# The last pass of merge and feed-forward as two streams of 320 columns, with five weight slots

## What was changed

Pass 3 is cut into two groups of columns, g = 0 (0 to 320) and g = 1 (320 to 640). A step does one group, and its semaphore counts are kept by group. A list `order` gives the sequence of (step, group) that all engines follow. The sample columns of the attention output lie in the same tile as the prompt columns, so that a group is one stretch of columns. The weight slots of pass 3 are five. Row loads, the stores of the first residual sum and the stores of the result are made by group. Passes 0 to 2 keep one group of 512.

```diff
-        ot = [sb(esp, f"ot{i}", [128, 4, 512], BF16) for i in range(2)]
-        ots = sb(esp, "ots", [128, 4, 128], BF16)
+        ot = [sb(esp, f"ot{i}", [128, 4, 640], BF16) for i in range(2)]
+        ots = ot[1][:, :, 512:640]
...
-            def cols(self, p):
-                return [(0, 512)] if p < 3 else [(0, 512), (512, 128)]
+            def cols(self, p, g):
+                return (0, 512) if p < 3 else ((0, 320), (320, 640))[g]
+
+            def last(self, p):
+                return 0 if p < 3 else 1
...
                 w = B.ws[B.slot(p, 4 + i // 4)]
-                for ci, (c0, n) in enumerate(cols):
-                    ps = take(("u", p, i, ci), a_relu, (p, i, ci))
-                    for kc in range(8):
-                        w0_ = (i % 4 * 8 + kc) * 128
-                        ins = T.matmul(ps[:, 0:n], lhsT=w[:, w0_:w0_ + 128], rhs=B.mx[:, kc, c0:c0 + n],
-                                       start=kc == 0, stop=kc == 7)
-                    ins.then_inc(p_up.h, p_up.up((p, i, ci)))
+                ps = take(("u", p, i, g), a_relu, (p, i, g))
+                for kc in range(8):
+                    w0_ = (i % 4 * 8 + kc) * 128
+                    ins = T.matmul(ps[:, 0:n], lhsT=w[:, w0_:w0_ + 128], rhs=B.mx[:, kc, c0:c1], start=kc == 0, stop=kc == 7)
+                ins.then_inc(p_up.h, p_up.up((p, i, g)))
...
             if kind == "n" and i % 2 == 1:
-                Y.wait_ge(v_x1.h, v_x1.at((p, i)))
-                Y.dma_start(out=X1_d[p, :, i - 1:i + 1, 0:B.width(p)], in_=B.ym[:, i - 1:i + 1, 0:B.width(p)]).then_inc(
-                    d_x1s.h, d_x1s.up((p, i), 16))
+                sync_x1(B, p, i, g)
                 if i < 5:
-                    sync_rows(B, p, "n", i // 2 + 2)
+                    sync_rows(B, p, "n", i // 2 + 2, g)
+                elif not last:
+                    sync_rows(B, p, "n", i // 2 - 2, g + 1)
...
-        B2 = Post(es3, "t", 640, 4, [3])
+        B2 = Post(es3, "t", 640, 5, [3])
+        order = [((w, mt), g) for mt in range(8) for g in range(2) for w in ("y", "z")]
+        order += [(("x", i), 0) for i in range(8)] + [(("x", i), 1) for i in range(3)] + [(("s1", 0), 0)]
+        order += [(("n", i), 0) for i in range(8)] + [(("x", i), 1) for i in range(3, 8)] + [(("u", i), 0) for i in range(2)]
+        order += [(("s1", 0), 1), (("s2", 0), 0)] + [(("n", i), 1) for i in range(8)] + [(("u", i), 0) for i in range(2, 8)]
+        order += [(("u", i), 1) for i in range(8)] + [(("s2", 0), 1)]
+        order += [(("u", 4 * k + i), g) for k in range(2, 8) for g in range(2) for i in range(4)]
+        order += [(("d", 0, q), 0) for q in range(3)]
+        order += [(("d", k, q), g) for k in range(1, 8) for g, k in ((0, k), (1, k - 1)) for q in range(3)]
+        order += [(("s3", 0), 0)] + [(("d", 7, q), 1) for q in range(3)] + [(("f", i), 0) for i in range(8)]
+        order += [(("s3", 0), 1)] + [(("f", i), 1) for i in range(8)]
...
         def pe_passes():
-            for st in STEPS:
-                pe_post(B2, 3, st)
+            for st, g in order:
+                pe_post(B2, 3, st, g)
```

More of the change, by code:

```diff
@@ L1180, in before, with pe_post @@
                 return p - 1 if p - 1 in self.passes else None
-        def pe_post(B, p, st):
+        def pe_post(B, p, st, g=0):
             kind, i = st[0], st[1]
-            cols = B.cols(p)
-            last = len(cols) - 1
+            c0, c1 = B.cols(p, g)
+            n = c1 - c0
             if kind == "y" or kind == "z":
@@ L1194, in pe_post @@
                 w = B.ws[B.slot(p, s)]
-                for ci, (c0, n) in enumerate(cols):
[L1196 to L1202, removed]
+                ps = take((kind, p, i, g), v_yz, (kind, p, i, g))
+                for h in range(4):
+                    rhs = ot[p % 2][:, h, c0:c1] if kind == "y" else B.hg[:, h, c0:c1]
+                    ins = T.matmul(ps[:, 0:n], lhsT=w[:, (i * 4 + h) * 128:(i * 4 + h + 1) * 128], rhs=rhs,
+                                   start=h == 0, stop=h == 3)
+                ins.then_inc(p_yz.h, p_yz.up((kind, p, i, g)))
             elif kind == "x":
@@ L1206, in pe_post @@
                 if i == 0:
-                    T.wait_ge(v_mt.h, v_mt.at((p, 7)))
+                    T.wait_ge(v_mt.h, v_mt.at((p, 7, g)))
                 w = B.ws[B.slot(p, 2 + i // 4)]
-                for ci, (c0, n) in enumerate(cols):
-                    ps = take(("x", p, i, ci), a_mix, (p, i, ci))
-                    for kc in range(8):
-                        w0_ = (i % 4 * 8 + kc) * 128
-                        ins = T.matmul(ps[:, 0:n], lhsT=w[:, w0_:w0_ + 128], rhs=B.mx[:, kc, c0:c0 + n],
-                                       start=kc == 0, stop=kc == 7)
-                    ins.then_inc(p_mix.h, p_mix.up((p, i, ci)))
+                ps = take(("x", p, i, g), a_mix, (p, i, g))
@@ L1221, in pe_post @@
                 else:
[L1222 to L1230, removed]
+                    T.wait_ge(a_dsq.h, a_dsq.at((p, 7, g)))
@@ L1231, in pe_post @@
+                if kind == "s3":
+                    ps = take((kind, p, g), v_s3, (p, g))
+                else:
+                    ps = take((kind, p, g), a_sum, (kind, p, g))
+                for kc in range(8):
+                    ins = T.matmul(ps[:, 0:n], lhsT=ones[:], rhs=B.s8[:, kc, c0:c1], start=kc == 0, stop=kc == 7)
+                ins.then_inc(p_sum.h, p_sum.up((kind, p, g)))
             elif kind == "u":
@@ L1234, in pe_post @@
                 if i == 0:
-                    T.wait_ge(a_xg.h, a_xg.at((p, 7)))
+                    T.wait_ge(a_xg.h, a_xg.at((p, 7, g)))
                 w = B.ws[B.slot(p, 4 + i // 4)]
-                for ci, (c0, n) in enumerate(cols):
-                    ps = take(("u", p, i, ci), a_relu, (p, i, ci))
[L1239 to L1242, removed]
-                    ins.then_inc(p_up.h, p_up.up((p, i, ci)))
+                ps = take(("u", p, i, g), a_relu, (p, i, g))
+                for kc in range(8):
+                    w0_ = (i % 4 * 8 + kc) * 128
+                    ins = T.matmul(ps[:, 0:n], lhsT=w[:, w0_:w0_ + 128], rhs=B.mx[:, kc, c0:c1], start=kc == 0, stop=kc == 7)
+                ins.then_inc(p_up.h, p_up.up((p, i, g)))
             elif kind == "d":
@@ L1247, in pe_post, with act_post @@
                     B.wait_slot(p, 12 + i)
+                    take(("d", p, i, g), a_dsq, (p, i, g))
                 if i == 0:
-                    T.wait_ge(v_h.h, v_h.at((p, QD[q + 1] - 1)))
+                    T.wait_ge(v_h.h, v_h.at((p, QD[q + 1] - 1, g)))
                 w = B.ws[B.slot(p, 12 + i)]
[L1251 to L1260, removed]
+                ps = bank[place["d", p, i, g]]
+                for f in range(QD[q], QD[q + 1]):
+                    ins = T.matmul(ps[:, 0:n], lhsT=w[:, f * 128:(f + 1) * 128], rhs=B.hT[:, f, c0:c1],
+                                   start=f == 0, stop=f == 31)
+                ins.then_inc(p_dn.h, p_dn.up((p, i, q, g)))
+        def act_post(B, p, st, g=0):
             kind, i = st[0], st[1]
-            cols = B.cols(p)
-            W, b4 = B.width(p), B.before(p)
+            c0, c1 = B.cols(p, g)
+            n, b4 = c1 - c0, B.before(p)
             if kind == "x":
@@ L1266, in act_post @@
                     A.wait_ge(d_ys[i // 2].h, d_ys[i // 2].at((b4, i + 1)))
[L1267 to L1270, removed]
+                A.wait_ge(p_mix.h, p_mix.at((p, i, g)))
+                A.copy(out=B.ym[:, i, c0:c1], in_=bank[place["x", p, i, g]][:, 0:n]).then_inc(a_mix.h, a_mix.up((p, i, g)))
@@ L1271, in act_post @@
             elif kind == "s1":
                 if b4 is not None:
[L1273 to L1278, removed]
@@ L1279, in act_post @@
-                A.activation(out=B.ra[:, 0:W], in_=B.ra[:, 0:W], func=AF.Exp, scale=-0.5).then_inc(
-                    a_sum.h, a_sum.up(("ra", p)))
+                    A.wait_ge(v_x1.h, v_x1.at((b4, 7, 0)))
+                A.wait_ge(p_sum.h, p_sum.at(("s1", p, g)))
+                A.activation(out=B.ra[:, c0:c1], in_=bank[place["s1", p, g]][:, 0:n], func=AF.Ln, bias=c_eps4,
+                             scale=1.0 / D).then_inc(a_sum.h, a_sum.up(("s1", p, g)))
+                A.wait_ge(a_sum.h, a_sum.at(("s1", p, g)))
@@ L1281, in act_post @@
+                A.activation(out=B.ra[:, c0:c1], in_=B.ra[:, c0:c1], func=AF.Exp, scale=-0.5).then_inc(
+                    a_sum.h, a_sum.up(("ra", p, g)))
             elif kind == "n":
-                A.wait_ge(v_x1.h, v_x1.at((p, i)))
+                A.wait_ge(v_x1.h, v_x1.at((p, i, g)))
                 if i == 0:
[L1284 to L1287, removed]
@@ L1288, in act_post @@
-                A.activation(out=B.s8[:, i, 0:W], in_=B.ym[:, i, 0:W], func=AF.Square).then_inc(
-                    a_msq.h, a_msq.up(("n", p, i)))
+                    A.wait_ge(p_sum.h, p_sum.at(("s1", p, g)))
+                    A.wait_ge(p_mix.h, p_mix.at((p, 7, g)))
```

(192 more changed lines are left out.)

44 lines of the change are left out of this document (19 added, 25 removed).

## The computation

```python
y_a = o.reshape(b, t, D_ATTN) @ w_a_out
y_b = (hseq * jax.nn.gelu(g_rnn)) @ w_b_out
mix = (jax.nn.sigmoid(g_a) * y_a + jax.nn.sigmoid(g_b) * y_b) @ w_o
x = x + rms_norm(mix, g_post_mix)
hf = jnp.square(jax.nn.relu(rms_norm(x, g_pre_ffn) @ w_up))
x = x + rms_norm(hf @ w_down, g_post_ffn)
```

## Where the time went without the edit

| what | before |
|---|---|
| time, median of 3 | 2489.96 us |
| time of the profiled execution | 2487.6 us |
| its span, slowest core | 2486.2 us |
| spans of the 8 cores | 2464.7 to 2486.2 us |
| TensorE busy, whole span | 2011.4 us (81%) |
| VectorE busy, whole span | 1856.3 us (75%) |
| ScalarE busy, whole span | 1759.8 us (71%) |
| TensorE busy in 2250 to 2300 us | 31.47 us, granted clock 0.90 |
| TensorE busy in 2300 to 2350 us | 34.13 us, granted clock 0.83 |
| TensorE busy in 2350 to 2450 us | 100 us, granted clock 1.00 |
| TensorE busy in 2450 to 2487 us | 10.94 us, granted clock 0.71 |

### Profiler output for the unedited kernel

The page is one execution under the profiler, slowest core; times in us unless marked ns, Lnnn a source line. Parts: engine busy times, 40 slices in busy tenths (PEclk is TensorE's granted clock), DMA queues, the critical chain, the costliest instruction groups (busy, mean ns, idle before and its releaser), DMA issues.

```text
span 2486.2 us, 39741 instructions; the slowest of 8 cores (2464.7 to 2486.2 us)
## 1 busy us (share of the span) xinstructions
PE 2011.4 (81%) x10590; PEld 797.9 (32%) x10590; DVE 1856.3 (75%) x2940; ACT 1759.8 (71%) x2455; POOL 161.2 (6%) x280
## 2 busy tenths in 40 slices
PE   2577988898995777789997779999786999946795
PEld 1233333343342232233332223333221333313453
DVE  2377878787873888989878988977899897764412
ACT  2376868686773887888877698988679898851421
POOL 2112121112113000000000000000000000000000
PEclk9889999999997789889999979999888999978898
DMA  7968788779766712422323432233342223125332
GB/s 148 196 134 207 195 224 195 237 178 253 154 190 200 196 44 92 155 81 103 124 98 106 144 120 94 81 115 115 105 138 93 82 81 115 64 97 206 132 140 81
DMA packets 115686, 342.66 MB, mean 138 GB/s; under 512 B 32032, under 2 KB 38192, under 8 KB 99216
## 3 DMA queue, kind: packets, MB, share of 16 engines
q1 hardware_dynamic: 94240, 252.13, 30.9%
q0 software_dynamic: 21232, 87.99, 16.7%
HBM read 299.94 MB, written 100.16 MB: 161 GB/s over the span
## 4 chain that ended last, share of the span: by engine, by line
PE 36%; DVE 30%; issue 14%; DMA 10%; ACT 8%; DVEq 1%; POOL 0%; ACTq 0%; SPq 0%; POOLq 0%
PE psum L1256 10%; DMA H_d<-sb_ii 5%; PE psum L1241 5%; DVE sb_ww L1088 5%; DVE sb_ee L1073 4%; ACT sb_ee L1040 4%; PE psum L406 4%; DVE sb_ee L1067 4%; PE psum L980 3%; DVE sb_fb L1070 3%; DVE sb_xn L354 2%; PE psum L448 2%; PE psum L1030 2%; PE psum L1004 2%; DVE sb_ii L594 2%
## 5 line engine op out<-in xcount | busy, mean ns | idle before, releaser
L1040 ACT ACTIVATE sb_ee<-psum 128x1024 bf16<-128x1024 f32 (+3 forms) x650 | 588.5, 906 | 26.9 <-PE psum L984 22.9
L1053 ACT ACTIVATE sb_lb<-sb_pp 128x1024 bf16<-128x1024 bf16 (+3 forms) x325 | 306.1, 942 | 116.4 <-DVE sb_pp L1078 105.1
L980 PE MATMUL psum<-sb_qt,sb_kv 64*128 64x512 bf16 (+3 forms) x1280 | 243.8, 374 | 158.4 <-ACT sb_ee L1040 135.4
L1061 ACT ACTIVATE sb_ab<-psum 128x1024 bf16<-128x1024 f32 (+3 forms) x325 | 294.2, 905 | 24.1 <-PE psum L994 21.6
L1088 DVE TENSOR_TENSOR sb_ww<-sb_ee,sb_ab 128x2048 bf16<-128x2048 bf16 x229 | 279.3, 1220 | 7.4 <-ACT sb_ab L1061 4.8
L1067 DVE TENSOR_SCALAR sb_ee<-sb_ee 128x2048 bf16<-128x2048 bf16 (+3 forms) x325 | 197.7, 608 | 85.5 <-ACT sb_ee L1040 84.5
L1073 DVE TENSOR_TENSOR sb_ee<-sb_fb,sb_ee 128x1024 bf16<-128x1024 bf16 (+3 forms) x325 | 199.3, 613 | 35.0 <-DVE sb_fb L1070 1.4
L1078 DVE TENSOR_TENSOR sb_pp<-sb_ee 128x1024 bf16<-128x1024 bf16 (+3 forms) x325 | 199.3, 613 | 34.1 <-DVE sb_ee L1073 0.5
L1030 PE MATMUL psum<-sb_ww,sb_kv 128*64 128x512 bf16 (+3 forms) x1280 | 193.6, 384 | 37.1 <-DVE sb_ww L1088 21.8
L980 PEld LDWEIGHTS psum<-sb_qt,sb_kv 64*128 64x128 bf16 x1280 | 70.2, 94 | 422.6 <-issue 420.8
L994 PE MATMUL psum<-sb_lb,sb_ntri 128*128 128x512 bf16 (+3 forms) x650 | 191.8, 380 | 0.2
(11 more groups left out here) (197 smaller groups left out, 2861.3 us busy)
## 6 DMA issues: line engine op xcount, KB each, us to landing
sb_wsa<-WP_d SPq DMA_DIRECT2D x60, 1024.0 KB, 6.0
sb_kv<-KV_d SPq DMA_DIRECT2D x160, 256.0 KB, 2.7
sb_xin<-xT SPq DMA_DIRECT2D x32, 1024.0 KB, 8.3
sb_wgt<-WG_d SPq DMA_DIRECT2D x40, 512.0 KB, 9.7
WP_d<-wp POOLq DMA_DIRECT2D x20, 1024.0 KB, 11.8
sb_wst<-WP_d SPq DMA_DIRECT2D x20, 1024.0 KB, 5.9
G_d<-sb_gst POOLq DMA_DIRECT2D x32, 512.0 KB, 7.0
sb_gina<-G_d SPq DMA_DIRECT2D x24, 512.0 KB, 4.5
```

The source lines that it names most:

```text
L980: ins = T.matmul(ZZ[g][:, h2, lo:512], lhsT=kv[i % NK][hb:hb + 64, 0, k0:k0 + 255:2], rhs=qt[M % 2][hb:hb + 64, hp, lo:512], start=True, s ...
L1040: A.activation(out=ee[n % NE][:, g, :, lo:512], in_=ZZ[g][:, :, lo:512], func=AF.Exp).then_inc(a_e.h, a_e.up((n, g)))
L1053: A.activation(out=lb[n % 3][:, :, lo:512], in_=pp[n % 2][:, :, lo:512], func=AF.Ln, bias=1.0).then_inc(a_l.h, a_l.up(n))
L1061: A.activation(out=ab[n % 2][:, :, lo:512], in_=XX[:, :, lo:512], func=AF.Exp).then_inc(a_x.h, a_x.up(n))
```

## Timing with the edit

The edit cost 0.76% of the run time.

| what | before | after |
|---|---|---|
| time, median of 4 | 2488.17 us (2484.01 to 2490.3) | 2506.79 us (2504.65 to 2508.44) |
| ratio to before | | 1.0076, 95% interval 1.0059 to 1.0094 |
| span, slowest core | 2486.2 us | 2505.6 us |
| TensorE busy | 2011.4 us | 2030.8 us |
| VectorE busy | 1856.3 us | 1868.4 us |

What follows compares the result with a forecast made beforehand. The last pass was taken as bound first by gate loads, then by TensorE, with two stretches where TensorE stands still. Gains of 9 and 2 less 3 made 8 us: 2482 us, range 2470 to 2491.

Steps and rivals of the forecast that it cites:

- matmul time itself stays: Last pass: 2 x 320 columns equal the 512 + 128 of before, with as many weight loads, so matmul time is unchanged.
- The gap between mix and up-projection: Last pass, TensorE still for 23.7 us: overlapping the two halves was to cut 21.5 to 12.5, 9 us gained.
- 11 were allowed: Normalizing one half: 8 us of VectorE, raised to 11 us for row loads of about 5 us with two row buffers.
- 1.0 us of VectorE a row tile: Normalizing: 505 ns estimated per 320-column VectorE operation, 1.0 us a row tile, 8 us a half.
- forecast at 7.5 and 4: Between mix and up-projection: TensorE waits some 7.5 us for the first half and 4 for the second.
- where the forecast had 1: Between mix and up-projection: about 1 us more lost after the extra clock drop of TensorE.
- The end: Last down matmul to span's end, 28 us: half the final rows run beside the last matmuls, 26 us counted, 2 gained.
- The gates: Gate stage: two more VectorE operations a tile and 1 MB more weights at its start, about 3 us lost.
- The stated way to a slower kernel: Half-width row and store transfers cost full landing time: 16 us a half, final rows 8 us longer, about 2497 us; slower 0.08.

## Looking back

### Why the prediction was wrong

Forecast was 2482 us, 8 us faster, by 9 us gained between mix and up-projection, 2 us at the end and 3 us lost at the gates, with matmul time unchanged. Measured was 2506.79 us.

**The step that failed: "matmul time itself stays".** The main cause of the measured outcome is TensorE's clock. In all four executions of the changed kernel one pair of neighbouring cores had a lower granted clock, 0.902 to 0.908 in the mean of the span where the other cores mostly had 0.915 to 0.922. In the profiled one it was 0.81 on cores 0 and 1 from 2310 us on, between the two levels of 1.2 and 2.4 GHz, with TensorE of core 0 busy without a break from 2321 us to the end of the down-projection. There a 320-column matmul took 163 ns instead of 136, and 864 of them 141.2 us instead of the 117.4 of core 5: 23.8 us, on a core that enters the last pass late and so sets the time. Taken off, I estimate 2505.6 - 23.8 = 2481.8 us for that core. The six cores of the same execution that kept the full clock ended at 2485.1 us or before; the slowest core before the change ended at 2486.2.

**It does not come from what was changed in the program alone.** The same program, unedited, took 2484.5 us in a later series (before: 2489.6) and 2494.8 us in another (before: 2500.2), ratios 0.9969 and 0.9974, and had a pair with both mean clocks at or below 0.911 in 1 of 16 executions. The kernel before had one or more in 4 of 35 in the three later series, which ran on three different chips; on which chip the first series ran is not known. With the matmuls cut 320 + 320 and nothing else, it was 0 of 8; with the changed kernel on four slots, 1 of 15; with the kernel before on five slots, 1 of 2; with halves but no shift, 3 of 8, one of them seen at 0.81 from 200 to 362 us, in code that the change does not touch. Several of these, in the kernel before three of the four, have both pairs of a die so low, and only two such executions have a trace. Whether the fifth slot makes it likelier stays open: five slots had it in 5 of 26 later executions and four slots in 5 of 58. Why all four executions of the first series had it and none of the four of before took as long is open too: in that series the changed kernel may have been nearer to whatever trips it, and no later series showed that.

**A stretch at 0.81 is not always 24 us.** In the two traces that have one it lasted 162.6 us (changed kernel) and 162.1 us (halves without the shift), and in the second it cost a core little or nothing by the start of the last pass (2235.2 us beside 2235.0 on a core without it). The 24 us were lost where it lay over the projections of a late core, in which TensorE is never idle.

**What the change does at full clock.** Windows of a late core of the changed kernel where all its cores had the full clock (the later series with 2484.5 us), and then of the slowest core of the kernel before (length, busy us and number of instructions of TensorE, of its weight loads, VectorE, ScalarE, GpSimd, then granted clock, DMA share, GB/s):

```profile
core 5 of [0, 1, 2, 3, 4, 5, 6, 7], span 2479.0 us
...
2270.90:2291.10 20.20, 20.11 (x136) 13.84 (x136) 10.04 (x22) 8.21 (x19) 0.00 (x0) 0.92 0.22 82
2291.10:2299.40 8.30, 0.00 (x0) 0.00 (x0) 4.26 (x9) 4.67 (x11) 0.00 (x0) 0.70 0.70 197
2299.40:2304.80 5.40, 5.35 (x21) 3.10 (x22) 2.88 (x7) 2.65 (x8) 0.00 (x0) 0.51 0.93 299
2304.80:2313.00 8.20, 8.20 (x61) 5.70 (x59) 4.18 (x10) 5.21 (x11) 0.00 (x0) 1.00 0.70 251
2313.00:2319.40 6.40, 0.03 (x1) 0.02 (x1) 3.92 (x8) 3.56 (x8) 0.00 (x0) 0.92 0.40 120
2319.40:2325.20 5.80, 5.79 (x22) 3.20 (x23) 3.58 (x8) 3.21 (x9) 0.00 (x0) 0.50 0.15 57
2325.20:2384.30 59.10, 59.10 (x437) 42.57 (x436) 26.05 (x53) 23.69 (x54) 0.00 (x0) 1.00 0.37 126
```

```profile
core 3 of [0, 1, 2, 3, 4, 5, 6, 7], span 2486.2 us
...
2272.70:2292.70 20.00, 19.93 (x128) 10.72 (x128) 5.77 (x7) 5.80 (x15) 0.00 (x0) 0.88 0.40 143
2292.70:2296.20 3.50, 1.99 (x13) 1.07 (x14) 0.83 (x1) 0.34 (x3) 0.00 (x0) 1.00 0.70 234
2296.20:2315.90 19.70, 0.38 (x8) 0.23 (x6) 13.23 (x16) 12.97 (x19) 0.00 (x0) 0.63 0.51 185
2315.90:2318.80 2.90, 2.90 (x8) 1.05 (x9) 0.00 (x0) 0.34 (x1) 0.00 (x0) 0.54 0.43 177
2318.80:2389.10 70.30, 70.30 (x523) 39.88 (x521) 25.58 (x31) 25.08 (x65) 0.00 (x0) 1.00 0.29 105
```

The two are single cores of two series. So the time of each stage is given here as a mean over cores too: all eight of the kernel before, the six cores at full clock of the changed kernel in the same series, and all eight of the changed kernel with five and with four slots in one later series. "Gates" is from the first branch matmul to the first mix matmul, "middle" from there to the first down matmul, "end" from there to the end of the span.

| kernel | gates | middle | end |
|---|---|---|---|
| before | 38.6 us | 117.4 us | 97.2 us |
| changed, same series | 40.0 us | 113.0 us | 94.6 us |
| changed, five slots, later series | 39.9 us | 112.8 us | 95.2 us |
| changed, four slots, that later series | 39.1 us | 112.9 us | 94.8 us |

- The gap between mix and up-projection, forecast at 9 us gained, gave 3.0 on the core shown (from the first mix matmul to the last of the up-projection 113.4 us against 116.4) and 4.4 in the means. Two terms were too small. Normalizing a half takes 14 us where 11 were allowed: from the end of the sum of squares to the first up matmul it is 13.8 and 14.0 us. The forecast of 1.0 us of VectorE a row tile held (548 + 492 ns), but a row load of 4.35 and 4.03 us stands in the middle of each half, and ScalarE work at both ends. So TensorE waits 8.3 and 6.4 us, forecast at 7.5 and 4. And TensorE comes back at 1.2 GHz after each idle stretch, for 5.4 and 5.8 us, half of which is lost, 5.6 us; before, it came back once, for 2.9 us, 1.4 lost. That is 4.2 us more where the forecast had 1, without a row for it. One long gap became two short ones with two slow restarts.
- The end, forecast at 2 us gained: from the start of the down-projection to the end of the span 94.7 us (2479.0 - 2384.3) against 97.1 (2486.2 - 2389.1), 2.4 gained, and 2.6 in the means. The size was right, and the reason as far as the chain of that core shows it; two transfers of rows still stand in it:

```profile
2455.53 3.84 DMA sb_rint<-X_d
...
2470.58 3.45 DMA sb_rint<-X_d
```

- The gates, forecast at 3 us lost, lost 0.2 us on the core shown (39.1 us against 38.9) and 1.3 in the means. The VectorE work of the stage is 22.0 us on both cores shown, with 0.9 us more between the operations on the changed kernel. The wait for gate loads is 27.6 us in the mean against 27.4 before. The fifth slot bears on it: in the one later series that has both, VectorE waited 27.9 us for gates with five slots and 26.4 with four, single cores from 26.4 to 29.4 and from 25.2 to 27.7. That is 1.5 us of the 4.2 by which the two medians differ (2494.8 and 2490.6); where the rest comes from is not shown.

On the cores shown the sum is 3.0 + 2.4 - 0.2 = 5.2 us, and in the means 4.4 + 2.6 - 1.3 = 5.7, beside 5.1 us (2489.6 - 2484.5) and 5.4 us (2500.2 - 2494.8) measured. Each of these two ratios includes 1.0 within its interval, so that "5 us faster at full clock" rests on both agreeing and on the traces. With four slots the gain is clear of noise: 2481.1 us against 2488.7, ratio 0.996 (0.9944 to 0.9976), and 2490.6 against 2500.2, ratio 0.9968 (0.9941 to 0.9996). The overlap itself is what gains: the same halves without the shift took 2493.8 us against 2488.7 before.

That the time at full clock comes near the forecast is in part luck, as the gap gave 4.6 to 6 us less than forecast and the gates cost 1.7 to 2.8 us less. The stated way to a slower kernel, 16 us for a half and 8 us more for the final rows, was seen in its first term by 3 of its 5 us (14 us where 11 were allowed) and not in its second, as the end gained. The range, 2470 to 2491 us, had no place for a lower clock in one pair; a loss of 24 us was simply not among its terms.

### What to carry to other kernels

On a kernel that all cores run, read the granted clock of every core and of the stretch before blaming a change: divide the length of a busy stretch by its number of matmuls, on the slowest core and on one that is like it, and run the same program again in another series. Splitting a gap in which TensorE stands still gains less than the idle time says, since each piece brings its own restart at half clock. Deeper prefetch need not be free where its transfers stand before the loads that the stage waits for: the fifth slot went with 1.5 us more of waiting for gates here, and bought nothing that was seen.

### What the runs showed of the hardware

- A third granted clock, 0.81, struck two neighbouring cores within 0.2 us of each other and left the other two of their die at 1.00, though these ran matmuls without a break as well. It appeared in the last pass in one traced execution (cores 0 and 1) and in the first stage in another (cores 2 and 3).
- It lasted 162.6 us on core 0 in the first and 162.1 us on both cores in the second. In the first, core 1 had done its last matmul at 2466.3 us, 6.5 us before the clock of core 0 rose; in the second TensorE was busy on both cores before and after the clock rose at 362 us. So the end did not need TensorE of the two cores to stop. Two stretches of one length do not show that the length is fixed.
- What it costs hangs on where it falls: 23.8 us over the projections of a late core, little or nothing from 200 to 362 us.
- A 320-column weight-and-matmul pair took 136 ns at 2.4 GHz, half of the 272 ns that a 512- and a 128-column one took together, so the cut itself costs nothing.
